# Reordering the decode-attention chunks of a two-layer decoder trunk, with smaller edits at the start, the projections and the end

## What was changed

In the chunks TensorE turns the exponentials of the chunk before and takes its values ahead of the second key tile instead of behind it; ScalarE copies the first key tile of the next chunk ahead of the exponentials; VectorE makes the negated running maximum in one operation behind the reduction. Beside that: the first two halves of two projections wait for one pair of banks alone, the squares of a layer norm are summed in two parts, the last output copies are split by half and over two engines, and products whose results nobody reads are put into gaps at the start and the end (`keep_clock`).

```diff
+            def keep_clock(bank, n):
+                for _ in range(n):
+                    pe.matmul(bank[:, 0:P], ident[:, :], ident[:, :], start=True, stop=True)
...
+            pe.wait_ge(setup_e, 3)
+            apart(pe, started)
+            keep_clock(PS[0][:, 0], 19)
             pe.wait_ge(setup_e, 4)
...
                     k_turns(i, 0)
                     gb_products(f[0])
-                    k_turns(i, 1)
                     if i > 0:
                         p_turns(i - 1)
                     gb_products(f[1])
                     if i > 0:
                         values(i - 1)
+                    k_turns(i, 1)
                     k_turns(i, 2)
...
-                for s in range(2):
-                    pe.wait_ge(evac_done[s], l * PAIR_USES + slot_use(WO) + 2)
-                out_halves(WO, l * 24, 0, 7)
+                pe.wait_ge(evac_done[0], l * PAIR_USES + slot_use(WO) + 2)
+                out_halves(WO, l * 24, 0, 2)
+                pe.wait_ge(evac_done[1], l * PAIR_USES + slot_use(WO) + 2)
+                out_halves(WO, l * 24, 2, 7)
...
+            keep_clock(PB[:, 3], 5)
             half_mean(4 * DEPTH - 1)
...
+            keep_clock(PB[:, 3], 17)
             half_var(4 * DEPTH - 1)
             pe.wait_ge(y_e, 2)
+            keep_clock(PB[:, 2], 14)
...
-                        act.activation(st[:, 7:8], st[:, 6:7], ACT.Exp, scale=SC_HD)
+                        act.activation(st[:, 7:8], st[:, 5 - i % 2:6 - i % 2], ACT.Exp, bias=nb, scale=-1.0)
...
+                k_copies(0, 0)
                 for i in range(CHUNKS):
-                    k_copies(i, 0)
                     gb_end(i, 0)
-                    k_copies(i, 1)
                     if i > 0:
                         p_turned_copies(i - 1)
                     gb_end(i, 1)
+                    k_copies(i, 1)
+                    k_copies(i, 2)
                     if i < 5:
                         gb_inv(i)
                         gb_high(i)
                     elif i == CHUNKS - 1:
                         gb_high(6)
-                    k_copies(i, 2)
...
+                    if i < CHUNKS - 1:
+                        k_copies(i + 1, 0)
                     exps(i)
...
-            y_out(2, 2, 3)
+            act.wait_ge(y_h, 1)
+            act.copy(NAT[2][:, 0:512], y_bank[2][:, 0, :]).then_inc(y_e, 1)
...
-                dve.wait_ge(ln_sq, 2 * q + 2)
-                for n in (4, 2):
-                    own.link(dve.tensor_tensor(SQ[:, 0:n, 0:w], SQ[:, 0:n, 0:w], SQ[:, n:2 * n, 0:w], ALU.add))
+                for p in range(2):
+                    dve.wait_ge(ln_sq, 2 * q + p + 1)
+                    apart(dve, started)
+                    x, y = SQ[:, 4 * p:4 * p + 2, 0:w], SQ[:, 4 * p + 2:4 * p + 4, 0:w]
+                    own.link(dve.tensor_tensor(x, x, y, ALU.add))
+                own.link(dve.tensor_tensor(SQ[:, 0:2, 0:w], SQ[:, 0:2, 0:w], SQ[:, 4:6, 0:w], ALU.add))
...
                         own.link(dve.reduce_max(st[:, 0:1], PB[:, i % 2, :], AX_X))
-                        own.link(dve.tensor_tensor(st[:, now:now + 1], st[:, 0:1], st[:, old:old + 1], ALU.max))
-                        dve.tensor_tensor(st[:, 6:7], st[:, old:old + 1], st[:, now:now + 1], ALU.subtract)
-                    dve.tensor_scalar(st[:, 4 + i % 2:5 + i % 2], st[:, now:now + 1], -SC_HD, None, ALU.mult).then_inc(ls_max, 1)
+                        low = st[:, old:old + 1]
+                    dve.tensor_scalar(st[:, now:now + 1], st[:, 0:1], -SC_HD, low, ALU.mult, ALU.min).then_inc(ls_max, 1)
```

More of the change, by code:

```diff
@@ L435, in trunk_program @@
                                                                 sem("ln_var"), sem("ln_sd"), sem("ln_norm"), sem("ln_aff"))
+        y_h = sem("y_h")
         y_t, y_e, y_d, out_y = sem("y_t"), sem("y_e"), sem("y_d"), [sem(f"out_y{i}") for i in range(3)]
@@ L526, in _ @@
                         load(s, use(s, USES[s]), wcol(w_in_v, l + 1, COL_QI + P * s))
-            sp.wait_ge(y_d, 1)
+            sp.wait_ge(y_d, 2)
             sp.dma_start(a["o_y"][0, 3 * P:4 * P, :], NAT[0][:, :]).then_inc(out_y[0], 16)
@@ L1187, in _ @@
                 down(NG - 1, 0, l * HIDDEN + 7 + 8 * (NG - 1))
-                for s in range(2):
-                    pe.wait_ge(evac_done[s], l * PAIR_USES + PAIR_USES + 1)
                 last = MLP + 2 * NG - 1
-                out_halves(last, l * 24 + 12, 0, 7)
+                pe.wait_ge(evac_done[0], l * PAIR_USES + PAIR_USES + 1)
+                out_halves(last, l * 24 + 12, 0, 2)
+                pe.wait_ge(evac_done[1], l * PAIR_USES + PAIR_USES + 1)
+                out_halves(last, l * 24 + 12, 2, 7)
                 half_mean(4 * l + 2)
@@ L1216, in _ @@
                     tr = y_transpose(t, c)
+                    if c == 3:
+                        tr.then_inc(y_h, 1)
                     if c == KC - 1:
@@ L1767, in _ @@
             ln_shift(4 * DEPTH - 1, 0, KC, parts=False)
-            y_out(2, 2, 3)
+            act.wait_ge(y_h, 1)
+            act.copy(NAT[2][:, 0:512], y_bank[2][:, 0, :]).then_inc(y_e, 1)
+            act.wait_ge(y_h, 3)
             act.wait_ge(out_y[1], 16)
-            y_out(4, 1, 4)
+            act.copy(NAT[1][0:RS, 0:512], y_bank[4][0:RS, 0, :]).then_inc(y_e, 1)
+            act.wait_ge(y_t, 3)
+            act.copy(NAT[2][:, 512:DM], y_bank[2][:, 1, :]).then_inc(y_e, 1)
+            act.wait_ge(y_e, 5)
+            act.dma_start(a["o_y"][0, 2 * P:3 * P, :], NAT[2][:, :]).then_inc(out_y[2], 16)
+            act.wait_ge(y_d, 3)
+            act.dma_start(a["o_ys"].rearrange("b s d -> (b s) d"), NAT[1][0:RS, :]).then_inc(out_y[1], 16)
             for i in range(3):
@@ L2174, in chunk_max @@
                 def chunk_max(i):
-                    now, old = 2 + i % 2, 3 - i % 2
+                    now, old = 4 + i % 2, 5 - i % 2
                     dve.wait_ge(ls_mm, l * CHUNKS + i + 1)
@@ L2181, in chunk_max @@
                         own.link(dve.reduce_max(st[:, 1:2], PB[:, 2, 0:RS], AX_X))
-                        own.link(dve.tensor_tensor(st[:, now:now + 1], st[:, 0:1], st[:, 1:2], ALU.max))
+                        own.link(dve.tensor_scalar(st[:, 2:3], st[:, 1:2], -SC_HD, None, ALU.mult))
+                        low = st[:, 2:3]
                     else:
                         own.link(dve.reduce_max(st[:, 0:1], PB[:, i % 2, :], AX_X))
-                        own.link(dve.tensor_tensor(st[:, now:now + 1], st[:, 0:1], st[:, old:old + 1], ALU.max))
-                        dve.tensor_tensor(st[:, 6:7], st[:, old:old + 1], st[:, now:now + 1], ALU.subtract)
-                    dve.tensor_scalar(st[:, 4 + i % 2:5 + i % 2], st[:, now:now + 1], -SC_HD, None, ALU.mult).then_inc(ls_max, 1)
+                        low = st[:, old:old + 1]
+                    dve.tensor_scalar(st[:, now:now + 1], st[:, 0:1], -SC_HD, low, ALU.mult, ALU.min).then_inc(ls_max, 1)
                 def chunk_add(i):
@@ L2343, in _ @@
             ln_scale(q, 0, KC, lows=False)
-            dve.wait_ge(y_t, 4)
+            dve.wait_ge(y_h, 2)
             dve.wait_ge(out_y[0], 16)
             apart(dve, started)
-            dve.tensor_copy(NAT[0][:, :], y_bank[3].rearrange("p b k -> p (b k)")).then_inc(y_d, 1)
+            dve.tensor_copy(NAT[0][:, 0:512], y_bank[3][:, 0, :]).then_inc(y_d, 1)
+            dve.wait_ge(y_t, 4)
+            dve.tensor_copy(NAT[0][:, 512:DM], y_bank[3][:, 1, :]).then_inc(y_d, 1)
+            dve.wait_ge(y_t, 5)
+            dve.wait_ge(out_y[1], 16)
+            dve.tensor_copy(NAT[1][0:RS, 512:DM], y_bank[4][0:RS, 1, :]).then_inc(y_d, 1)
 def constants():
```

## The program it belongs to

```python
def _gathered_attention(q, kg, vg, valid):
    ...
    logits = jnp.einsum('bqngd,bqjnd->bqngj', qg, kg).astype(jnp.float32) * (HEAD_DIM ** -0.5)
    logits = jnp.where(valid[:, :, None, None, :], logits, -jnp.inf)
    p = jax.nn.softmax(logits, axis=-1).astype(vg.dtype)
    o = jnp.einsum('bqngj,bqjnd->bqngd', p, vg)
    ...
def _merge_and_ffn(x, attn, cy, bg, ga, gb, w_oa, w_ob, w_o, ln1_g, ln1_b, w_up, w_down, ln2_g, ln2_b):
    branch_a = attn @ w_oa
    branch_b = (bg * cy) @ w_ob
    mix = (jax.nn.sigmoid(ga) * branch_a + jax.nn.sigmoid(gb) * branch_b) @ w_o
    x = _layernorm(ALPHA * x + mix, ln1_g, ln1_b)
    hdn = jnp.square(jax.nn.relu(x @ w_up))
    return _layernorm(ALPHA * x + hdn @ w_down, ln2_g, ln2_b)
```

## The kernel as it stood

| | before |
|---|---|
| median of 3 runs | 2239.43 us (2236.26 to 2243.29) |
| the profiled execution, its own time | 2236.89 us |
| its span in the trace | 2234.8 us |
| TensorE matmul busy | 2154.4 us, 96% |
| VectorE, ScalarE, GpSimd busy | 51%, 38%, 48% |
| share of TensorE in the chain that ended last | 86% |
| granted TensorE clock, 20 to 40 us | 0.84 |
| granted TensorE clock, 480 to 620 us (chunks of the first layer) | 1.00 |
| granted TensorE clock, 2222 to 2228 us | 0.51 |

### One profiled run, no edit

The page is one execution under the profiler, slowest core; times in us unless marked ns, Lnnn a source line. Parts: engine busy times, 40 slices in busy tenths (PEclk is TensorE's granted clock), DMA queues, the critical chain, the costliest instruction groups (busy, mean ns, idle before and its releaser), DMA issues.

```text
span 2234.8 us, 45210 instructions
## 1 busy us (share of the span) xinstructions
PE 2154.4 (96%) x17071; PEld 2039.8 (91%) x17087; DVE 1143.7 (51%) x2221; ACT 838.7 (38%) x1521; POOL 1071.3 (48%) x1318
## 2 busy tenths in 40 slices
PE   7999999999999999999999999999999999999997
PEld 7998899987699999999999889999877989999996
DVE  2789555546665512122477895555567472212125
ACT  4245344435414423222243544444353252223133
POOL 4543333356565345555644333333665644556461
PEclk9999999999999999999999999999999999999998
DMA  5422222148723123222333322222685322232231
GB/s 145 146 77 74 67 58 66 58 161 293 274 76 104 57 81 89 85 85 85 108 86 126 87 73 57 67 57 67 223 307 199 104 76 66 85 94 85 85 102 52
DMA packets 331215, 239.52 MB, mean 107 GB/s; under 512 B 10648, under 2 KB 310920, under 8 KB 331064
## 3 DMA queue, kind: packets, MB, share of 16 engines
q1 hardware_dynamic: 303768, 152.85, 24.2%
q0 software_dynamic: 21248, 77.07, 9.5%
q10 hardware_dynamic: 6048, 7.48, 1.0%
HBM read 232.42 MB, written 4.96 MB: 106 GB/s over the span
## 4 chain that ended last, share of the span: by engine, by line
PE 86%; DVE 3%; DMA 3%; ACT 3%; issue 3%; POOL 2%; ACTq 0%; SPq 0%; DVEq 0%; POOLq 0%
PE PS L676 63%; PE PS L657 9%; PE PS L1036 3%; PE PB L946 2%; POOL WL L537 2%; PE PB L919 2%; PE PB L1088 1%; PE PB L1048 1%; PE PB L799 1%; PE PB L931 1%; DVE X L1826 1%; DMA ST<-in_w_down_dram 1%; PE PB L834 1%; ACT WH L1226 1%; DMA KVB<-in_cache_k_dram,IDXH 1%
## 5 line engine op out<-in xcount | busy, mean ns | idle before, releaser
L537 POOL TENSOR_TENSOR WL<-ST,WH 128x256 fp32r<-128x256 f32 x1160 | 926.3, 830 | 1029.4 <-ACT WH L1226 1029.0
L1226 ACT CAST WH<-ST 128x1024 fp32r<-128x1024 f32 x290 | 303.5, 1048 | 810.3 <-PE PS L676 655.4
L676 PE MATMUL PS<-AXh,WH 128*128 128x280 f32 (+2 forms) x2656 | 576.9, 298 | 2.5 <-POOL WL L537 2.4
L676 PE MATMUL PS<-AXl,WH 128*128 128x280 f32 (+2 forms) x2656 | 554.5, 290 | 0.0
L676 PE MATMUL PS<-AXh,WL 128*128 128x280 f32 (+2 forms) x2656 | 553.6, 290 | 0.0
L676 PEld LDWEIGHTS PS<-AXh,WH 128*128 128x128 f32 x2656 | 416.3, 189 | 10.7 <-issue 5.9
L676 PEld LDWEIGHTS PS<-AXl,WH 128*128 128x128 f32 x2656 | 420.8, 189 | 0.0
L676 PEld LDWEIGHTS PS<-AXh,WL 128*128 128x128 f32 x2656 | 419.4, 189 | 0.0
L676 PE MATMUL PS<-AHh,WH 128*128 128x280 f32 (+1 forms) x1152 | 242.5, 292 | 0.0
L676 PE MATMUL PS<-AHl,WH 128*128 128x280 f32 (+1 forms) x1152 | 240.2, 290 | 0.0
L676 PE MATMUL PS<-AHh,WL 128*128 128x280 f32 (+1 forms) x1152 | 239.4, 289 | 0.0
(11 more groups left out here) (300 smaller groups left out, 3085.9 us busy)
## 6 DMA issues: line engine op xcount, KB each, us to landing
ST<-in_w_in_dram SPq DMA_DIRECT2D x114, 512.0 KB, 3.8
ST<-in_w_up_dram SPq DMA_DIRECT2D x64, 512.0 KB, 4.0
ST<-in_w_down_dram SPq DMA_DIRECT2D x64, 512.0 KB, 3.5
ST<-in_w_conv_out_dram SPq DMA_DIRECT2D x16, 512.0 KB, 3.5
ST<-in_w_attn_out_dram SPq DMA_DIRECT2D x16, 512.0 KB, 3.6
ST<-in_w_o_dram SPq DMA_DIRECT2D x16, 512.0 KB, 3.6
XIN<-in_x_prompt_dram ACTq DMA_DIRECT2D x4, 512.0 KB, 7.8
o_y_dram<-NAT ACTq DMA_DIRECT2D x3, 512.0 KB, 2.7
```

Source lines behind the costliest of these rows:

```text
L537: e = pool.tensor_tensor(WL[slot][:, k:k + 2, :], ST[s][:, k:k + 2, :], WH[slot][:, k:k + 2, :].bitcast(F32), ALU.subtract)
L676: mm = pe.matmul(out[:, h, 0:w], x[:, k, :], y[:, k, r0 + w * h:r0 + w * h + w], start=(k == 0 and y is hi and x is WH[slot]), stop=(k == ...
L1226: act.copy(WH[slot][:, :, :], ST[s][:, :, :]).then_inc(hi_done[s], 1)
```

## On the chip

The edit cost 0.57% of the run time.

The changed kernel takes 2253.3 us (median of 16 runs, 2250.65 to 2259.4) against 2240.79 us before (16 runs): a ratio of 1.0057 with a 95% interval of 1.0048 to 1.0067. It is slower by 0.57%, some 13 us. The profiled execution took 2252.73 us, its span in the trace is 2249.3 us, 14.5 us more than before.

A forecast was written before the change was run, and what follows sets the result against it. The prediction took TensorE, busy for 96% of the span, as the bound, so only gaps, slow clock and tail count. Gains of 7 (chunks) + 4 (projections) + 3 (tail) + 1 (start) = 15 us gave 2224 us, range 2214 to 2234.

The forecast's parts named there:

- the sentence on the other side: GpSimd's key gather waits for the moved tile, delaying value gathers and weight rests: 24 us lost, 2248 us; slower 0.05.
- The key tiles: Chunks, second key tile's transposes: most of 14.7 us of TensorE waits goes, a third to a half returns; 7 us gained.
- the two neighbouring tiles' 0.29 us stops: Chunks: the second of two adjacent key tiles waits for the first one's copies, about 0.2 us in each of 16, 3 us.
- the turned exponentials: Chunks with a short fill: TensorE still waits for the exponentials, some 4 us coming back.
- The projections: At L657, starting two halves on the first bank pair removes 4.1 us of waiting; counted as 4 us.
- The start: Filling the 5.0 us gap may save the clock that fell to 0.84 over the next 20 us; at most 3, counted 1.
- The end: Tail: shorter addition of squares, split output copies and faster transposes together gain 3 us.
- The addition of squares: Tail: the first addition of squares, 1.30 us, is halved, gaining 0.6 us.
- the transposes at the higher clock: Tail: transposes that ran at a clock of 0.51 gain about 1 us.
- the split copies: Tail: output copies of 1.00 us, split over two engines and partly done early, gain 1.2 us.

## Review

### Why the prediction was wrong

It forecast 2224 us, 15 us faster; measured were 2253.3 us, 0.57% slower.

**The main cause.** In the changed kernel the second key tile is turned behind the values. GpSimd gathers keys and values in a fixed order, the next chunk's second key tile ahead of the values; its gather has to wait until that tile's buffer is free, so the value gathers behind it in the queue went out later. From the start of the last value gather to the first value product there were 7.1 to 9.7 us before, in the third to seventh chunk of either layer, and 5.1 to 6.9 us after, while a value gather takes 6.1 us (before) or 6.2 us (after, both medians) to land. TensorE's time at the value products grew by 11.2 us over both layers. With the value gathers issued ahead of that one key gather, and nothing else touched, the changed kernel went from 1.0057 to 0.9975 of the kernel before, and the value products from 43.3 back to 31.5 us. The Trainium skill's "DMA: Bandwidth & Descriptors", in its section on the anatomy of one DMA on GpSimd's path, fits 2.0 us and the bytes over 436 GB/s; for these 512 KB that would be an estimate of 3.2 us. The trace's 6.2 us decides: by the page's figure the later gathers would still have been in time.

**The step that failed** is the sentence on the other side: slower was given little chance "since a chunk's gathers were issued several microseconds before use". The mechanism was named, and it was the one that came; its price of 24 us (1.5 us in each of 16 chunks) was too high, since ten chunks paid up to 2.6 us each and the value products 11.2 us in all, but the sum held nothing for it. What was missing was the other number, how many microseconds a landing takes. The lead and the landing were both in the trace of before: in the tightest chunk the last gather landed 6.5 us after its start, 0.6 us ahead of its use, and the change was about to put the tile's 1.1 us and its gather's 1.2 us ahead of it.

**The key tiles, 7 us forecast.** The forecast was that most of 14.7 us of waiting goes and 3 and 4 us come back elsewhere. The wait did go: the key tiles took 11.7 us less, even with the two neighbouring tiles' 0.29 us stops (4.6 us in 16 chunks, forecast 3). But TensorE now met the turned exponentials 1.1 us sooner, the time of the tile that had stood ahead of them, and waited there: 7.4 us, forecast 4. Net 4.3 us instead of 7, right in kind. Another 3.3 us went to the gate products; 2.5 us of it are two waits for GpSimd's weight rests, which stand behind the delayed gathers, though kernels with the same chunks differ by up to 2 us there. With the tile put back in its old place, and the key copies and the short maximum chain kept, the kernel took 0.9925 of the time before: the gain came from those two, and the moved tile gave more than all of it away: the chunks of both layers took 249.6 us before, 234.5 with the tile in its old place and 260.3 with it moved.

**The projections, 4.1 us forecast, nothing gained.** The forecast was that two halves started on the first bank pair save these 4.1 us of waiting. With this split alone the kernel took 1.0003 of the time before: the wait was gone, and 4.8 us of waiting for the weights' low parts stood behind it (0.7 us before). A load, a copy and GpSimd's rest set the pace there, and a start ahead of them is given back.

**The start, 1 us forecast, nothing gained.** The forecast was that products in a gap of 5.0 us keep the clock up. They did at first: the granted clock was 1.00 from 20 to 26 us, where it had been 0.50, and TensorE was 1.8 us ahead by 27 us. But the next stage waits for ScalarE, 3.2 us instead of 0.9 at 37 us, and behind that wait the granted clock fell to 0.53 from 38 to 40 us, where it had been 1.00. By 43 us TensorE was 2.1 us behind the kernel before. In the four other traces with this edit it was 0.2 to 2.8 us behind there, in the two without 0.2 and 2.0, so the traces show no gain.

**The end, 3 us forecast, 2.2 us seen** in the trace. The addition of squares gained 0.6 us (forecast 0.6) and the transposes at the higher clock 0.9 (forecast 1); behind the transposes, where the split copies stand, it was 0.3 us (forecast 1.2). The rest came from the stretch ahead of the transposes.

**What the sum did not hold.** The edits at the start, the norms and the end, without those of the chunks and the projections, made the kernel slower by 0.29% (0.18 to 0.41), about 6.5 us, in spite of the better end. The loads of four of the six weight matrices landed in 3.8 to 4.0 instead of 3.5 to 3.6 us in every kernel with these edits, and the four projections, which wait for their weights, fell behind the kernel before by 2.1 to 7.2 us in all in the traces of these kernels, by 0.6 and 0.8 us in the two others. That the edits, the slower loads and the later projections go together is shown; which of the edits does it, and why the loads are slower, is open.

**The balance.** With the chunks as before, the side edits and the split took 1.0023 of the time before; by the difference of the ratios the chunks made the other 0.34%, about 5 and 8 us. In the traces the chunks take 260.3 us against 249.6 to 254.5 in the four kernels whose chunks are those of before. That the gathers' transport is not the limit is shown by the chunks' 234.5 us with the tile put back, with the same gathers.

### What to carry to other kernels

Where one engine issues transfers in a fixed order, an operation that is moved on another engine moves every transfer that stands behind the one that waits for it: write down the queue's order, and for each transfer its lead over its use and its landing time, and take the shift from the difference. A wait that is removed ahead of a stage that waits for its weights is not a gain: look for the wait behind it first. And run the parts of a combined change singly; here the two best edits were hidden by a third and by side edits that had been counted as gains.

### What the runs showed of the hardware

- A gather of 512 KB by index landed in 6.1 to 6.2 us (median) in the kernel before, a plain load of the same size in 3.5 to 4.0 us.
- In the maximum chain of the kernel before, each of the 17 VectorE operations on two 128x1 operands that ran beside a tensor operation of GpSimd took 0.28 to 1.36 us, and each of the 11 others 0.16 us. Beside the issue of a gather such an operation was not slowed (0.17 us in one that was timed), beside a tensor operation of 0.70 us it took 0.79 us. The Trainium skill's "SBUF — State Buffer", in its section on the two separate sides, says that VectorE's operations with two SBUF inputs and GpSimd's that read SBUF share a pair of ports under an exclusive lock, where "the other fully blocks"; these numbers agree.
- In the kernel before, putting one key gather ahead of the value gathers shifted GpSimd's tensor operations off VectorE's chain: 8.6 us at the key tiles were gained by that chance, which hid a cost of 10.8 us at the value products.
- A 512 KB load of four of the six weight matrices took 0.2 to 0.4 us longer (medians) in all five kernels that had the edits at the start, the norms and the end. The reason is open.
